# Weight blocks stored as two blocks of half rows, fetched in 4 KB pieces

### What does this kernel compute?

```python
u = rmsnorm(h, g_mix)
z = u @ w_in                              # 2048 x 7184
y_h = hgrn2(z[...]); y_g = gla(z[...])    # two gated recurrences over the tokens
h = h + concat(y_h, y_g) @ w_out          # 2048 x 2048
h = h + square(relu(rmsnorm(h, g_mlp) @ w_up)) @ w_down     # 2048 x 8192, 8192 x 2048
h = h + sigmoid(rmsnorm(h, g_ple) @ w_pg) * (p @ w_pp)      # 2048 x 2048, 256 x 2048
out = rmsnorm(h, g_final)
```

### What does the change do?

The host stores each 128 x 2048 block as two blocks of 128 x 1024, the left halves of all rows and then the right halves. The transfer of a block takes row q of the first and row q of the second and puts them side by side in partition q of the same place in SBUF, in one instruction with the same semaphore. The last two blocks, which already came as two halves, read each half as one solid stretch. The block of `w_code` and the first block of `xT` and of one column group stay as they are.

```diff
--- before.py
+++ after.py
@@ -543,13 +543,16 @@
                             sp.dma_start(w_dst[:, w], w_src[k]).then_inc(w_first_landed[k], 16)
                         sp.dma_start(dst[:, i * HALF:(i + 1) * HALF], own_src[i]).then_inc(own_first_landed[i], 16)
                 elif n == len(items) - 2:
-                    sp.dma_start(dst[:, 0:HALF], src[:, 0:HALF]).then_inc(last_landed[0], 16)
-                    sp.dma_start(dst[:, HALF:], src[:, HALF:]).then_inc(landed[slot], 16)
+                    sp.dma_start(dst[:, 0:HALF], pieces(src, 2)[0]).then_inc(last_landed[0], 16)
+                    sp.dma_start(dst[:, HALF:], pieces(src, 2)[1]).then_inc(landed[slot], 16)
                 elif n == len(items) - 1:
-                    sp.dma_start(dst[:, 0:HALF], src[:, 0:HALF]).then_inc(landed[slot], 16)
-                    sp.dma_start(dst[:, HALF:], src[:, HALF:]).then_inc(last_landed[1], 16)
+                    sp.dma_start(dst[:, 0:HALF], pieces(src, 2)[0]).then_inc(landed[slot], 16)
+                    sp.dma_start(dst[:, HALF:], pieces(src, 2)[1]).then_inc(last_landed[1], 16)
+                elif first == H_CODE:
+                    sp.dma_start(dst, src).then_inc(landed[slot], 16)
                 else:
-                    sp.dma_start(dst, src).then_inc(landed[slot], 16)
+                    sp.dma_start(dst.rearrange("q (a d) -> q a d", a=2), pieces(src, 2).rearrange("a q d -> q a d"))\
+                        .then_inc(landed[slot], 16)
                 if n == 7:
                     sp.dma_start(const[:, :], io["const"]).then_inc(small_landed, 16)
                     sp.dma_start(p_raw[:, :, :], io["pT"]).then_inc(small_landed, 16)
@@ -2032,6 +2035,11 @@
     return block_.reshape(P, n, D // n).transpose(1, 0, 2).reshape(P, D)
 
 
+def halves_apart(blocks):
+
+    return np.ascontiguousarray(blocks.reshape(*blocks.shape[:-1], 2, HALF).swapaxes(-2, -3)).reshape(blocks.shape)
+
+
 def pair_blocks(w):
 
     return np.ascontiguousarray(w.reshape(2, P, 2, 2, S).transpose(2, 1, 3, 0, 4)).reshape(1, 2, P, D)
@@ -2056,21 +2064,22 @@
     w_in = np.asarray(w_in[0])
     w_code = np.tile(w_in[:, IN_W - RANK:].reshape(KT, P, 1, RANK), (1, 1, P // RANK, 1)).transpose(1, 0, 2, 3)
     w_code = np.ascontiguousarray(w_code).reshape(P, D)
-    w_blocks = column_blocks(w_in[:, :IN_W // S * S])
-    w_blocks[COL_GK // S, 0] = in_pieces(w_blocks[COL_GK // S, 0], 4)
-    w_blocks[COL_GQ // S, 0] = in_pieces(w_blocks[COL_GQ // S, 0], 2)
+    w_rows = column_blocks(w_in[:, :IN_W // S * S])
+    w_blocks = halves_apart(w_rows)
+    w_blocks[COL_GK // S, 0] = in_pieces(w_rows[COL_GK // S, 0], 4)
     shared = {"in_cols": cols, "in_const": constants(), "in_w_in": w_blocks,
               "in_w_code": w_code, "in_w_gla_gate": np.tile(np.asarray(w_gla_gate[0]), (P // RANK, 1)),
-              "in_w_out": column_blocks(np.asarray(w_out[0])), "in_w_up": row_blocks(np.asarray(w_up[0])),
-              "in_w_down": column_blocks(np.asarray(w_down[0])), "in_w_pg": column_blocks(np.asarray(w_pg[0])),
-              "in_w_pp": pair_blocks(np.asarray(w_pp[0]))}
+              "in_w_out": halves_apart(column_blocks(np.asarray(w_out[0]))), "in_w_up": halves_apart(row_blocks(np.asarray(w_up[0]))),
+              "in_w_down": halves_apart(column_blocks(np.asarray(w_down[0]))), "in_w_pg": halves_apart(column_blocks(np.asarray(w_pg[0]))),
+              "in_w_pp": halves_apart(pair_blocks(np.asarray(w_pp[0])))}
     in_maps = []
     for core in range(CORES):
         upto = OWN * (core + 1)
         padded = np.zeros((P, KT, S), np.float32)
         padded[:, :, S - upto:] = xT[:, :, :upto]
-        blocks = np.ascontiguousarray(padded.reshape(P, CHUNKS_OF, D).transpose(1, 0, 2))
-        blocks[0] = in_pieces(blocks[0], 4)
+        rows = np.ascontiguousarray(padded.reshape(P, CHUNKS_OF, D).transpose(1, 0, 2))
+        blocks = halves_apart(rows)
+        blocks[0] = in_pieces(rows[0], 4)
         in_maps.append({"in_xT": blocks, "in_xT_own": np.ascontiguousarray(xT[:, :, upto - OWN:upto]),
                         "in_pT": np.ascontiguousarray(pT[:, :, upto - OWN:upto]), **shared})
     res = run_bass_kernel_spmd(nc, in_maps, core_ids=list(range(CORES)))
```

### Where does the old version spend its time?

One profiled execution on the slowest core, in us unless ns is written; L12 is line 12 of the kernel. 1 busy time (PEld: TensorE's weight loads), 2 busy tenths in 40 slices (PEclk: granted clock), 3 DMA queues, 4 the chain that ended last, 5 costly groups with the idle time before them and its releaser, 6 DMA issues.

```text
span 922.9 us, 12495 instructions; the slowest of 8 cores (915.6 to 922.9 us)
## 1 busy us (share of the span) xinstructions
PE 833.7 (90%) x3718; PEld 622.7 (67%) x3718; DVE 721.8 (78%) x842; ACT 600.0 (65%) x771; POOL 62.4 (7%) x59
## 2 busy tenths in 40 slices
PE   9999999999999999998788899998998877787786
PEld 6887787788888888887666565656575544444454
DVE  4858789986776645686799999999988878777774
ACT  6725776535457633565577889898976666666773
POOL 0000234300000311000000000000000000000023
PEclk9999999999999999999799999999999999999998
DMA  8955454444444444599899999999999999999990
GB/s 269 327 178 168 152 168 138 138 137 138 137 137 137 147 169 140 162 321 333 290 326 342 337 342 338 339 338 344 336 340 338 341 342 336 341 334 347 342 323 33
DMA packets 34483, 236.41 MB, mean 256 GB/s; under 512 B 3824, under 2 KB 4080, under 8 KB 6512
## 3 DMA queue, kind: packets, MB, share of 16 engines
q1 hardware_dynamic: 34272, 235.07, 75.7%
q10 hardware_dynamic: 144, 0.52, 0.2%
HBM read 235.06 MB, written 0.52 MB: 255 GB/s over the span
## 4 chain that ended last, share of the span: by engine, by line
PE 44%; DVE 14%; SPq 13%; DMA 11%; issue 10%; ACT 7%; DVEq 0%; ACTq 0%; POOL 0%; POOLq 0%
SPq L552 13%; DVE lo L1017 8%; DMA raw<-in_w_down 7%; PE ps L1647 6%; PE ps L1649 6%; PE ps L1648 6%; ACT w_hi L615 4%; DMA raw<-in_w_pg 4%; PE ps L1642 3%; PE ps L1644 3%; PE ps L1643 3%; PE ps L1820 2%; DVE t L1092 2%; PE ps L1821 2%; PE ps L1633 2%
## 5 line engine op out<-in xcount | busy, mean ns | idle before, releaser
L1017 DVE TENSOR_TENSOR lo<-raw,w_hi 128x1024 fp32r<-128x1024 f32 x426 | 511.5, 1238 | 121.3 <-ACT w_hi L615 119.5
L615 ACT ACTIVATE w_hi<-raw 128x1024 fp32r<-128x1024 f32 x428 | 436.3, 1052 | 133.1 <-DMA raw<-in_w_down 47.0
L1852 PE MATMUL ps<-w_hi,a_stat 128*128 128x512 f32 x256 | 110.5, 432 | 40.2 <-DVE lo L1017 40.1
L1647 PE MATMUL ps<-u,w_hi 128*128 128x512 f32 x320 | 126.9, 397 | 3.7 <-DVE lo L1017 3.4
L1649 PE MATMUL ps<-u,lo 128*128 128x512 f32 x320 | 124.9, 390 | 0.0
L1648 PE MATMUL ps<-u,w_hi 128*128 128x512 f32 x320 | 124.7, 390 | 0.0
L1820 PE MATMUL ps<-w_hi,x_stat 128*128 128x512 f32 x256 | 109.6, 428 | 14.0 <-DVE lo L1017 12.1
L1852 PEld LDWEIGHTS ps<-w_hi,a_stat 128*128 128x128 f32 x256 | 48.4, 189 | 90.0 <-issue 83.9
L1853 PE MATMUL ps<-lo,a_stat 128*128 128x512 f32 x256 | 101.5, 397 | 0.0
L1821 PE MATMUL ps<-lo,x_stat 128*128 128x512 f32 x256 | 101.1, 395 | 0.0
L1820 PEld LDWEIGHTS ps<-w_hi,x_stat 128*128 128x128 f32 x256 | 48.2, 188 | 59.8 <-issue 53.6
(11 more groups left out here) (228 smaller groups left out, 994.6 us busy)
## 6 DMA issues: line engine op xcount, KB each, us to landing
raw<-in_w_up SPq DMA_DIRECT2D x64, 1024.0 KB, 18.2
raw<-in_w_down SPq DMA_DIRECT2D x64, 1024.0 KB, 33.3
raw<-in_w_in SPq DMA_DIRECT2D x54, 1024.0 KB, 5.9
raw<-in_w_out SPq DMA_DIRECT2D x16, 1024.0 KB, 11.8
raw<-in_w_pg SPq DMA_DIRECT2D x15, 1024.0 KB, 33.3
raw<-in_xT SPq DMA_DIRECT2D x3, 1024.0 KB, 18.7
raw<-in_xT SPq DMA_DIRECT2D x4, 256.0 KB, 6.5
raw<-in_w_in SPq DMA_DIRECT2D x4, 256.0 KB, 7.0
```

What stands on the lines that cost most here:

```text
L615: act.activation(w_hi[:, hf % STAGES, :], raw_half(hf), ACT.Copy).then_inc(w_hi_ready, 1)
L1017: v.tensor_tensor(lo_half(hf), raw, hi.bitcast(F32), ALU.subtract).then_inc(w_lo_ready, 1)
L1647: pe.matmul(out, hi[:, w], u[:, k, 0, :], start=first, stop=False)
L1852: pe.matmul(ps[:, bank, :], stat[:, k + i, :], hi[:, w], start=k + i == first, stop=False)
```

### How fast was the old version?

| | us |
|---|---|
| time, median of 3 | 928.51 |
| span of the profiled execution, slowest core | 922.9 |
| spans of the 8 cores | 915.6 to 922.9 |
| TensorE busy | 833.7 |
| VectorE busy | 721.8 |
| ScalarE busy | 600.0 |
| data read from HBM by the core | 235.06 MB |

### What was expected?

The weight stream was taken to bound more than half of the kernel; with nothing removed from the path, further pieces at 1 ns each add 1.3 us, giving 929.8 us, between 922 and 939.

### What happened to the run time?

The edit cost 1.2% of the run time.

The kernel with the change takes 940.68 us (median of 4 runs, 939.32 to 941.71) against 928.64 us before (median of 4). The ratio is 1.0124, with a 95% interval of 1.0104 to 1.0144: slower by 12.0 us. In some executions the cores of one die have a lower granted clock and the time is some 5% longer (984.86 us beside a median of 929.55 for the kernel before), and the ratios leave these out.

A forecast was written before the change was run, and what follows sets the result against it.

The forecast's parts named there:

- What bounds the kernel: Slices 18 to 39 of 40, about 507 us: the weight stream bounds the kernel at some 340 GB/s; TensorE has room.
- the first part costs nothing: Before slice 18, engines are busy at 0.43 and TensorE for 198.0 of 200 us, so piece size costs nothing.
- The price of a further piece: In the weight stream, each further 4 KB piece was taken to cost 1 ns, 0.3% of the stream, 1.3 us.
- upper bound: If 2 KB pieces caused all the opening's slowness, an extra piece costs at most (400 - 387) / 3, 4 ns: 5.6 us.
- the dear case: In the weight stream, a further piece costing 10 ns would give 941 us; slower by over 0.2% had chance 0.35.
- the engine's own pace: At share 0.43, an 8 KB piece takes 394 ns, set by the engine itself; other cores' load does not show.
- Better overlap from two places of DRAM: In the stream, engines read 2% quicker per byte: 10 us shorter, 918 us; chance of faster by over 0.2%: 0.23.

### Why was the prediction wrong?

The main cause: every piece holds its DMA engine for a fixed 9 ns beside the time for its bytes, and in the stretch where the weight stream is the bound the change doubles the pieces. There it splits 160 blocks of 128 rows, so each of the 16 engines gets 160 x 128 / 16 = 1,280 further pieces; the 12.0 us that the change added are 9.4 ns for each. That it is the number of pieces is shown by rows cut by gaps in DRAM in the last four weights: in 8 KB pieces the kernel took 929.76 us (ratio to before 1.0001), in 4 KB pieces 942.90 us and in 2 KB pieces 965.63 us, which is 10.3 ns and 9.4 ns for each further piece (1,272 and 3,832 of them on an engine). The records of single packets show the same 9 ns directly: their median duration is 309 ns for 8 KB, 159 ns for 4 KB and 84 ns for 2 KB.

- **What bounds the kernel** was said rightly: the stream from about 390 us on, with a DMA share of 1.00 and TensorE busy for 231 of 270 us from 560 to 830 us. The rate there fell from 339 to 329 GB/s, the last weights landed some 15 us later in the traces, and the end moved with them.
- **That the first part costs nothing** was right. With the change made for `xT` and `w_in` alone the ratio was 1.0010 (0.9997 to 1.0024).
- **The price of a further piece** was the step that failed. The forecast took 1 ns, 1.3 us in all, with 4 ns and 5.6 us as an upper bound. The measured price is 9 to 10 ns by the times, 9 ns by the single packets, and 9 ns by the rates against rows of 8 KB with gaps on the same chip. (The rates of the two traces, 340 and 328 GB/s, would give 14 ns, but the one before is of an execution some 4 us shorter than usual.) A price of 10 ns was named as the dear case, and the 941 us given for it are what was measured; it was left outside the range.
- **Why the upper bound was no bound.** In the opening, from 8 to 16 us, the engines take 400 ns for 8 KB of data beside 387 later. The forecast divided these 13 ns by the three further pieces of data that comes in 2 KB pieces alone. But the opening mixes pieces of 2, 4 and 8 KB, and fewer further pieces make each one dearer, not cheaper. The trace of the kernel before counts them for 8 to 16 us on core 0:

```profile
DMA packets 965, 2.71 MB, mean 339 GB/s; under 512 B 109, under 2 KB 109, under 8 KB 893
```

Without the 109 shortest, 856 packets carry 2.71 MB, which is 2.6 for each 8 KB, or 1.6 further ones. By the forecast's own measure a piece then costs 13 / 1.6, some 8 ns, and the change about 10 us (estimates). So the trace before held nearly the right price.
- **Why even the 4 ns were put down to 1.** The forecast took 333 GB/s, the rate over the DMA share for 8 KB pieces at share 0.43, as a sign that small pieces are not what makes the opening slow, and the engine's own pace as 394 ns. The share is no such ruler where engines are partly idle. The single 8 KB packets of the kernel before have the same median there as in the full stream, 309 ns, while their means differ from core to core, from 389 to 415 ns beside 383 to 385 in the stream. And two cores of the same run, with the change in, have shares of 0.41 and 0.55 for the same traffic, as the windows of its cores 2 and 4 show; by that measure they would make 349 and 264 GB/s:

```profile
100.00:390.00 290.00, 288.00 (x1381) 239.49 (x1380) 207.94 (x276) 162.51 (x250) 46.33 (x37) 1.00 0.41 143
...
100.00:390.00 290.00, 287.95 (x1381) 239.47 (x1380) 208.06 (x275) 162.60 (x251) 46.36 (x37) 1.00 0.55 145
```

- **Better overlap from two places of DRAM**, the way to a faster kernel that was named, did not show, and neither did a cost of two places. With the layout of the change but each solid half fetched by its own transfer the kernel took 940.25 us (ratio 1.0111), as long as with both halves in one transfer (940.68 us, 1.0124).
- **The shorter queue** was not foreseen: SyncE is held longer while issuing, and a `w_down` block lands 23.2 us after its issue in place of 33.3. It is an effect and costs nothing that can be measured. With 8 KB pieces and at most seven blocks in flight they landed after 21.7 us, and the ratio was 0.9999 (0.9985 to 1.0013). The chain of waits, in which SyncE's queue grew from 13% to 23%, would have misled here: it names the engine that was held, not what held it.

The Trainium skill, on its page "DMA: Bandwidth & Descriptors", section "Why small descriptors are slow (HBM only)", tells of a fixed overhead of about 3 cycles per packet on the engine's internal bus and of 32 bytes of descriptor metadata for each operation. By the 32 bytes per cycle at 850 MHz in the section "Specifications" of the same page of the Trainium skill these are 4 cycles or some 5 ns for each piece, an estimate from the page alone. The runs agree in kind, a fixed cost for each piece, and measure about twice as much, 9 to 10 ns; the measurement decides.

The fixed 9 ns do not come from the load of the other cores: the medians of 309 and 159 ns are the same where each core reads some 145 GB/s as where it reads 328 or 339. Left open: what the engine does in those 9 ns, and why the mean packet takes longer than the median one, 384 ns beside 309 with 8 KB pieces.

### What carries over to other kernels?

Where a transfer stream is the bound, count the contiguous pieces on each DMA engine and price each one, from the durations of single packets of two sizes or from a run that is saturated with pieces of that size; here it was 9 ns, and 4 KB in place of 8 KB cost 1.2% of the time and 2 KB 3.8%. When a price is worked out from a mixed stretch, count the pieces in it: to take all of them for the smallest gives the lowest price, not the highest. In one transfer from two places 512 KB apart, or in two transfers from solid halves, 4 KB pieces cost the same. A rate divided by the busy share of DMA engines that are partly idle says little about what a piece costs; compare rates with a control on the same chip, and check that a profiled execution is as long as the timed ones. A chain that moves onto the issuing queue calls for a test before it is blamed.

### What was unexpected about the hardware?

- Most packets take one duration: 309 ns for 8 KB, 159 for 4 KB and 84 for 2 KB, within 3 ns in 65%, 81% and 90% of the packets of the full stream (the kernel before, the change, gaps behind 2 KB).
- A block that meets an idle queue lands sooner in smaller pieces: a 1 MB block of `w_in` took 5.9 us from issue to landing in 8 KB pieces (the kernel before with seven blocks in flight) and 4.9 us in 4 KB pieces (the change for `xT` and `w_in` alone), both on one chip. With the engines saturated 4 KB pieces move 2% less in a second (328 GB/s beside 335, gaps behind both). The kernel could not use that, since TensorE is busy for 198 of 200 us in that part.
- With more and smaller pieces SyncE is held in the issuing instruction at less data under way. Time from issue to landing x rate gives the data under way: for `w_down` 33.3 us at 339 GB/s, some 10.8 blocks, before; 23.2 us at 329 GB/s, 7.3 blocks, with the change; and 17.7 us at 313 GB/s, 5.3 blocks, with 2 KB pieces. All are deep enough to keep the engines at a share of 1.00 (1.02 with 2 KB pieces). The line for the last:

```profile
raw<-in_w_down SPq DMA_DIRECT2D x64, 1024.0 KB, 17.7
```
